# High and low weight words interleaved in a slot, and other filler matmuls ahead of w_up, in a hybrid decoder layer on one core

## The chip, the core and the metric

The kernel runs on one core of a Trainium2 chip. The metric is the device time of one execution in microseconds (us), as the median of several executions. TensorE multiplies, ScalarE (ACT) and VectorE (DVE) prepare operands and evacuate results, SyncE (SP) and GpSimd (POOL) issue the transfers.

## The reference

One layer: an input projection, two kinds of mixing heads (a gated linear recurrence and causal pooling), an output projection, and then the MLP, to which the change belongs. All in float32:

```python
h2 = rmsnorm(x, norm_mlp_g)
f = jax.nn.relu(jnp.einsum('btd,df->btf', h2, w_up))      # w_up   2048 x 8192
x = x + jnp.einsum('btf,fd->btd', f * f, w_down)          # w_down 8192 x 2048
```

512 prompt tokens and 8 sample tokens go through the layer together as 520 columns, in two halves of 260 (HALF).

## The kernel before

To keep float32 accuracy from one-pass matmuls, each operand is split: a high part, rounded to the type float32r, and a low part, the difference. A product is three matmuls: high weights by high data, high weights by low data, low weights by high data.

The two MLP products use a Strassen-like scheme of seven block products (PRODUCTS) in place of eight. For w_up there are 32 turns m (UP_PAIRS), one for each pair of output tiles, each of seven products r; a product has 8 contraction tiles (KP) by three kinds, so 24 matmuls of 128 weight columns by 260 data columns. That is 32 x 7 x 24 = 5376 matmuls. w_down has 48 segments of 1 to 6 contraction tiles (CUTS, SEGMENTS), again seven products each and three kinds, in all 5376 matmuls as well. `product(m, r)` issues them, at L897. In w_up (from turn 1 on) the three kinds of a contraction tile follow one another; in w_down a kind runs over all its tiles before the next one begins.

The weights of a product stand in a slot. There are three slots (SLOTS), used in turn by product number q, at the byte addresses slot_at. `weights_high(q)` on ScalarE (L1180) copies the block's weights, or a sum of two blocks, into the slot's high part; `weights_low(q)` on VectorE (L1823) subtracts that high part from the same weights and writes the slot's low part. VectorE also makes the block sums themselves (`block_sums`, L1800 to L1814), adds up the products and prepares the data of the next stage. A slot is written again as soon as the product that read it is done (semaphore u_used), so both engines run up to two or three products ahead of TensorE. In w_up a slot is 8 KB in each partition: first 4 KB of high words, [8 tiles, 128 columns], then 4 KB of low words. In w_down a part is [6 tiles, 128] and the low one begins at half of D_SLOT.

Ahead of w_up TensorE runs fillers (L905): matmuls whose results nobody reads, into a bank that the first product overwrites, on data that is there already. They are to keep TensorE at work while the first weights are prepared. The list WARM has 14 of 512 columns and 24 of 128. They wait for the evacuation of the stage before and for the first data set (s_hi).

Elsewhere TensorE reads weights without a step as well: w_in and w_out (L698, L701, L704), column sums (L916, L931) and transposes (L948).

Of the kernel before, what the change touches and what calls it, by code (L numbers as in the profile page):

```python
# [27 lines left out]
F32R = mybir.dt.float32r  # L28
# [4 lines left out]
P = 128  # L33
D = 2048
KC = D // P
PROMPT = 512
SAMPLES = 8
TOK = PROMPT + SAMPLES
HALF = TOK // 2
# [13 lines left out]
KP = KC // 2  # L53
# [3 lines left out]
SLOTS, WINDOW, D_SETS = 3, 6, 8  # L57
# [9 lines left out]
A11, S3, A12, A22, S1, S2, S4 = range(FORMS)  # L67
PRODUCT_FORM = (A11, S1, A12, S3, S4, S2, A22)
BANK_A, BANK_C, BANK_B, BANK_D = range(4)
PRODUCT_BANK = (BANK_A, BANK_B, BANK_A, BANK_C, BANK_B, BANK_D, BANK_C)  # L70

WARM = 14 * (512,) + 24 * (128,)
PRODUCT_OPENS = (True, True, False, True, False, True, False)

IN_ORDER, LAST_ORDER = tuple(range(PRODUCTS)), (0, 1, 2, 4, 5, 3, 6)
# [79 lines left out]
D_SLOT = 2 * WINDOW * P * 4  # L155
# [49 lines left out]
def build(nc, x_prompt, x_sample, state_lru_h, state_conv, state_pool, norm_mix_g, w_in, conv_w, conv_b,  # L205
# [3 lines left out]
    with ExitStack() as ctx:  # L209
# [10 lines left out]
        def at_byte(name, offset, shape, dt=F32):  # L220
            return nc.alloc_sbuf_tensor_at(name, shape, dt, offset=arena_at + offset)
# [26 lines left out]
        s_high = [v[:, 0] for v in sets] + [late_high[:, n] for n in range(2)]  # L248
# [6 lines left out]
                    for b, at in enumerate((Y_HIGH_AT + FREE_Y, W_AT))]  # L255
        t_sum = at_byte("t_sum", AUX_AT, [P, KP, P])
        slot_at = (Y_LOW_AT + FREE_Y, Y_LOW_AT + FREE_Y + 2 * KP * P * 4, W_AT + 2 * KP * 256 * 4)
        u_high = [at_byte(f"u_high{b}", at, [P, KP, P], F32R) for b, at in enumerate(slot_at)]
        u_low = [at_byte(f"u_low{b}", at + KP * P * 4, [P, KP, P], F32R) for b, at in enumerate(slot_at)]
        parts = at_byte("product_parts", STAGE_AT + 2 * PAIR_BYTES, [P, 4, HALF])  # L260
        p1_copy, p5_copy, p57, u2 = (parts[:, n] for n in range(4))
        f_out = [at_byte(f"f_out{b}", STAGE_AT + b * PAIR_BYTES, [P, 4, HALF]) for b in range(2)]
# [14 lines left out]
        d_even += [at_byte(f"d_even{b}", at, [P, 2, 256]) for b, at in ((2, AUX_AT), (3, AUX_AT + 2 * SHORT_ROWS))]  # L277
        d_odd += [at_byte(f"d_odd{b}", at, [P, 2, 256]) for b, at in
                  ((2, AUX_AT + SHORT_ROWS), (3, Y_LOW_AT + FREE_Y + 2 * ROWS_BYTES))]
        d_high = [at_byte(f"d_high{b}", at, [P, WINDOW, P], F32R) for b, at in enumerate(slot_at)]  # L280
        d_low = [at_byte(f"d_low{b}", at + D_SLOT // 2, [P, WINDOW, P], F32R) for b, at in enumerate(slot_at)]
        part_out = [at_byte(f"part_out{b}", Y_LOW_AT + D_ROWS + b * PAIR_BYTES, [P, 4, HALF]) for b in range(2)]
        f_in1 = at_byte("f_in1", STAGE_AT, [P, FORMS, HALF])
        x3_at = [slot_at[1] + D_SLOT] + [at + b * PAIR_BYTES for at in (Y_HIGH_AT + FREE_Y, W_AT) for b in range(3)] + [STAGE_AT]
# [17 lines left out]
        ps = ctx.enter_context(nc.psum_tensor("ps", [P, 8, 512], F32))  # L302
# [5 lines left out]
        at = [0]  # L308
# [7 lines left out]
        q = flat[:, 0:2 * TOK].rearrange("p (h t) -> p h t", h=2)  # L316
# [103 lines left out]

        def slot_of(q):
            if q < UP_Q:
                return u_high[q % SLOTS][:], u_low[q % SLOTS][:]
            first, end = SEGMENTS[(q - UP_Q) // PRODUCTS][1:]
            return d_high[q % SLOTS][:, 0:end - first, :], d_low[q % SLOTS][:, 0:end - first, :]

# [258 lines left out]
        def _(pe):  # L685
# [173 lines left out]
            def product(m, r):  # L859
                q = PRODUCTS * m + (LAST_ORDER.index(r) if m == ALL_M - 1 else r)  # L860
                form, bank_at = PRODUCT_FORM[r], 4 * (m % 2) + PRODUCT_BANK[r]
                out = ps[:, bank_at, 0:HALF]
                wh, wl = slot_of(q)
                tiles = [(s_high[k], s_low[k]) for k in range(KP)]
                if m >= UP_PAIRS:
# [34 lines left out]

            pe.wait_ge(pair_evac, 11)
            pe.wait_ge(s_hi, 2)
            for n in WARM:
                x = s_high[0][:, S3:S3 + (2 if n > HALF else 1), 0:min(n, PROMPT // 2)]
                pe.matmul(ps[:, BANK_D, 0:n], s_high[0][:, A11, 0:P], x, start=True, stop=True)  # L905
            for m in range(UP_PAIRS):
                if m == 1:
                    pe.wait_ge(mean_ready, 2)
                for r in range(PRODUCTS):
                    product(m, r)  # L910
                    if m == 0 and r == 2:
                        pe.wait_ge(sq_summed, OUT_PAIRS)
                        pe.wait_ge(pair_evac, 12)
                        for a in range(2):
                            for t in range(2):
                                mm = pe.matmul(ps[:, 4 + a, 0:HALF], ones[:], scratch[:, 2 + t, a * HALF:(a + 1) * HALF],  # L916
                                               start=(t == 0), stop=(t == 1))
# [42 lines left out]
            for m in range(16):  # L960
                turn_back(m)
                if m == LATE_TOTALS:
# [7 lines left out]
                              stop=True).then_inc(half_total, 1)  # L970
# [7 lines left out]
        def _(act):  # L978
# [187 lines left out]
            def weights_high(q):  # L1166

                m, r = divmod(q, PRODUCTS)
                if q < SLOTS:
                    act.wait_ge(unit_used, 158 if q == 0 else 160)  # L1170
                else:
                    act.wait_ge(u_used, q - SLOTS + 1)
                if which_product(q) in (0, 2, 4):
                    if q < UP_Q:
                        act.wait_ge(rows_in[1 if r else 0][m % 2], 16 * (m // 2 + 1))
                    else:
                        act.wait_ge(d_rows_in[1 if r else 0][(m - UP_PAIRS) % 4], 16 * ((m - UP_PAIRS) // 4 + 1))
                if which_product(q) in t_ready:
                    act.wait_ge(t_ready[which_product(q)], m + 1)
                act.activation(slot_of(q)[0], weights_of(q), ACT.Copy).then_inc(u_hi, 1)  # L1180
# [171 lines left out]
        def _(dve):  # L1352
# [463 lines left out]
            def weights_low(q):  # L1816

                m, r = divmod(q, PRODUCTS)
                dve.wait_ge(u_hi, q + 1)
                if which_product(q) in t_ready:  # L1820
                    dve.wait_ge(t_ready[which_product(q)], m + 1)
                high, low = slot_of(q)
                dve.tensor_tensor(low, weights_of(q), high.bitcast(F32), ALU.subtract).then_inc(u_lo, 1)  # L1823
# [248 lines left out]
```

## Time and profile before

| what | value |
|---|---|
| median of 3 executions | 1842.81 us (1841.32 to 1845.66) |
| span of the profiled execution | 1841.4 us |
| TensorE matmul busy | 1812.1 us, 15016 matmuls |
| VectorE busy | 1478.1 us |
| ScalarE busy | 924.6 us |
| GpSimd busy | 132.9 us |

The span runs from the first to the last instruction of the profiled execution; 1.4 us of the median lies around it. Matmuls overlap in the records (one of 260 columns is shown with some 282 ns, but the next starts long before that), so the pace is read from start to start, or as a stretch divided by its matmuls. Weight loads have rows of their own (PEld), and they overlap matmuls.

### The profile page before, as it was taken

The page shows a single profiled execution, that of the slowest core. Times are in us where ns is not written, and L with a number is a line of the kernel's source. Part 1 is how long each engine was busy: PE and PEld are TensorE (multiplying, and loading weights), DVE is VectorE, ACT ScalarE, POOL GpSimd, SP SyncE. Part 2 cuts the span into 40 slices and gives each one's busy share as a digit, 9 for nine tenths or more (in the row PEclk, how much of TensorE's full clock was granted, in tenths as well). Part 3 has the DMA queues.
Part 4 walks back from the last instruction along what each step waited for, and adds up shares of the span by engine and source line. Part 5 has one row for each costly group of instructions (what it writes and reads, how often), then busy time and mean ns, then how long its engine had stood idle before and what let it go on. Part 6 is the DMA issues. An engine that isn't in the chain of part 4 may idle for free. (4 is left out here: it accounts for less than half of the span.)

```text
span 1841.4 us, 38079 instructions
## 1 busy us (share of the span) xinstructions
PE 1812.1 (98%) x15016; PEld 1805.0 (98%) x15016; DVE 1478.1 (80%) x2039; ACT 924.6 (50%) x1322; POOL 132.9 (7%) x224
## 2 busy tenths in 40 slices
PE   7999999999999999999999999899999999999998
PEld 7999999999999999999999999899999999999998
DVE  7777785545488888888888888899888888889897
ACT  6555533333344454454445445555555555556565
POOL 3000000200000000000000000110000000001100
PEclk9999999999999999999999999999999999999999
DMA  8333333344354444544444452788666776767742
GB/s 275 103 92 91 97 98 93 116 152 139 99 171 148 160 146 163 173 135 156 148 161 146 143 173 90 213 233 238 185 179 179 199 181 181 192 168 206 230 114 93
DMA packets 209979, 288.19 MB, mean 157 GB/s; under 512 B 9437, under 2 KB 186089, under 8 KB 209808
## 3 DMA queue, kind: packets, MB, share of 16 engines
q1 hardware_dynamic: 185552, 186.75, 33.0%
q0 software_dynamic: 23984, 99.19, 18.7%
q8 instruction: 107, 1.75, 0.4%
q14 instruction: 48, 0.39, 0.1%
q10 hardware_dynamic: 288, 0.11, 0.0%
HBM read 222.00 MB, written 64.53 MB: 156 GB/s over the span
## 5 line engine op out<-in xcount | busy, mean ns | idle before, releaser
L897 PE MATMUL ps<-forms,u_high 128*128 128x260 f32 x2688 | 490.4, 282 | 0.7 <-DVE product_parts L1833 0.7
L897 PEld LDWEIGHTS ps<-forms,u_high 128*128 128x128 f32 x2688 | 413.0, 188 | 0.9 <-issue 0.9
L897 PE MATMUL ps<-forms,u_low 128*128 128x260 f32 x1344 | 374.8, 282 | 0.6 <-DVE u_low L1823 0.6
L897 PE MATMUL ps<-forms,d_high 128*128 128x260 f32 x2240 | 373.6, 283 | 1.0 <-DVE product_parts L1833 1.0
L897 PEld LDWEIGHTS ps<-forms,d_high 128*128 128x128 f32 x2240 | 314.4, 188 | 1.2 <-ACT d_high L1180 1.1
L897 PE MATMUL ps<-f_forms,d_high 128*128 128x260 f32 x1344 | 265.4, 283 | 4.2 <-ACT d_high L1180 1.6
L897 PEld LDWEIGHTS ps<-forms,u_low 128*128 128x128 f32 x1344 | 250.7, 188 | 0.8 <-DVE u_low L1823 0.8
L1363 DVE TENSOR_TENSOR w_low<-raw,w_high 128x512 fp32r<-128x512 f32 x160 | 109.0, 689 | 137.0 <-ACT w_high L992 135.8
L897 PEld LDWEIGHTS ps<-f_forms,d_high 128*128 128x128 f32 x1344 | 204.9, 188 | 6.7 <-ACT d_high L1180 3.7
L897 PE MATMUL ps<-forms,d_low 128*128 128x260 f32 x1120 | 192.5, 283 | 0.0
L992 ACT ACTIVATE w_high<-raw 128x512 fp32r<-128x512 f32 x160 | 99.4, 628 | 180.7 <-PE ps L704 174.6
L698 PE MATMUL ps<-h_high,w_high 128*128 128x260 f32 x768 | 156.2, 285 | 2.8 <-DVE h_low L1588 1.7
L897 PEld LDWEIGHTS ps<-forms,d_low 128*128 128x128 f32 x1120 | 158.7, 188 | 0.0
L1823 DVE TENSOR_TENSOR d_low<-d_odd,d_high 128x768 fp32r<-128x768 f32 (+4 forms) x144 | 124.5, 865 | 40.1 <-ACT d_high L1180 38.9
L1180 ACT ACTIVATE d_high<-d_odd 128x768 fp32r<-128x768 f32 (+4 forms) x144 | 111.2, 772 | 89.1 <-PE ps L897 85.3
L1180 ACT ACTIVATE u_high<-odd_rows 128x1024 fp32r<-128x1024 f32 x96 | 101.3, 1055 | 107.7 <-PE ps L897 107.4
L701 PE MATMUL ps<-h_low,w_high 128*128 128x260 f32 x768 | 155.3, 284 | 0.0
L704 PE MATMUL ps<-h_high,w_low 128*128 128x260 f32 x768 | 155.0, 283 | 0.0
L1823 DVE TENSOR_TENSOR u_low<-odd_rows,u_high 128x1024 fp32r<-128x1024 f32 x96 | 117.6, 1225 | 45.8 <-ACT u_high L1180 45.8
L897 PE MATMUL ps<-f_forms,d_low 128*128 128x260 f32 x672 | 134.4, 283 | 3.0 <-DVE d_low L1823 3.0
L897 PE MATMUL ps<-forms_high,u_high 128*128 128x260 f32 x448 | 125.9, 283 | 0.0
L897 PE MATMUL ps<-forms_high,u_low 128*128 128x260 f32 x448 | 125.7, 283 | 0.0
(305 smaller groups left out, 3578.5 us busy)
## 6 DMA issues: line engine op xcount, KB each, us to landing
even_rows<-in_w_up_dram SPq DMA_DIRECT2D x32, 1024.0 KB, 5.6
odd_rows<-in_w_up_dram SPq DMA_DIRECT2D x32, 1024.0 KB, 5.8
d_even<-in_w_down_dram SPq DMA_DIRECT2D x33, 768.0 KB, 7.1
d_odd<-in_w_down_dram SPq DMA_DIRECT2D x33, 768.0 KB, 5.2
raw<-in_w_in_dram SPq DMA_DIRECT2D x96, 256.0 KB, 2.7
sums_spill<-part_out POOLq DMA_DIRECT2D x40, 520.0 KB, 5.4
scratch<-f_spill POOLq DMA_DIRECT2D x20, 910.0 KB, 7.1
f_spill<-f_out POOLq DMA_DIRECT2D x32, 520.0 KB, 4.7
```

The source lines that it names most:

```text
L698: pe.matmul(out, wh, high[:, k, a * HALF:(a + 1) * HALF], start=first, stop=False)
L701: pe.matmul(out, wh, low[:, k, a * HALF:(a + 1) * HALF], start=False, stop=False)
L704: mm = pe.matmul(out, wl, high[:, k, a * HALF:(a + 1) * HALF], start=False, stop=last)
L897: mm = pe.matmul(out, w[:, k, :], x[:, form, :], start=(PRODUCT_OPENS[r] and at == 0), stop=at == len(steps) - 1, skip_group_check=True)
L992: act.activation(w_high[:, j % RING].rearrange("p k e -> p (k e)"), raw[:, j % RING, :], ACT.Copy).then_inc(hi_ready, 1)
L1180: act.activation(slot_of(q)[0], weights_of(q), ACT.Copy).then_inc(u_hi, 1)
L1363: dve.tensor_tensor(w_low[:, s].rearrange("p k e -> p (k e)"), raw[:, s, :], w_high[:, s].rearrange("p k e -> p (k e)").bitcast(F32), ALU. ...
L1823: dve.tensor_tensor(low, weights_of(q), high.bitcast(F32), ALU.subtract).then_inc(u_lo, 1)
```

## The change

Two things are changed.

In a slot, the high and the low word of a weight now stand side by side: the slot is [tiles, 128 columns, 2], high is element 0 and low is element 1 of the last axis. The slot's place and size stay. ScalarE writes, VectorE reads and writes, and TensorE loads every second 4-byte word, with a step of 8 bytes, where each ran over neighbouring words before. Data, order, counts and waits of the instructions stay.

The fillers become 42 matmuls instead of 38, all with the same weights as before (the first 128 columns of the first data set): 10 that read one column 260 times (a broadcast), 8 of 260 columns, 6 of 512, 8 of 384 and 10 of 256.

```diff
-WARM = 14 * (512,) + 24 * (128,)
...
-        u_high = [at_byte(f"u_high{b}", at, [P, KP, P], F32R) for b, at in enumerate(slot_at)]
-        u_low = [at_byte(f"u_low{b}", at + KP * P * 4, [P, KP, P], F32R) for b, at in enumerate(slot_at)]
+        u_both = [at_byte(f"u_both{b}", at, [P, KP, P, 2], F32R) for b, at in enumerate(slot_at)]
+        u_high, u_low = ([v[:, :, :, part] for v in u_both] for part in range(2))
...
-        d_high = [at_byte(f"d_high{b}", at, [P, WINDOW, P], F32R) for b, at in enumerate(slot_at)]
-        d_low = [at_byte(f"d_low{b}", at + D_SLOT // 2, [P, WINDOW, P], F32R) for b, at in enumerate(slot_at)]
+        d_both = [at_byte(f"d_both{b}", at, [P, WINDOW, P, 2], F32R) for b, at in enumerate(slot_at)]
+        d_high, d_low = ([v[:, :, :, part] for v in d_both] for part in range(2))
...
-                return u_high[q % SLOTS][:], u_low[q % SLOTS][:]
+                return u_high[q % SLOTS], u_low[q % SLOTS]
...
-            for n in WARM:
-                x = s_high[0][:, S3:S3 + (2 if n > HALF else 1), 0:min(n, PROMPT // 2)]
-                pe.matmul(ps[:, BANK_D, 0:n], s_high[0][:, A11, 0:P], x, start=True, stop=True)
+            first_set = s_high[0].rearrange("p r t -> p (r t)")
+            for times, w, x in (
+                (10, first_set[:, 0:P], first_set[:, HALF:HALF + 1].broadcast_to([P, HALF])),
+                (8, first_set[:, 0:P], first_set[:, 0:HALF]),
+                (6, first_set[:, 0:P], first_set[:, HALF:HALF + 512]),
+                (8, first_set[:, 0:P], first_set[:, HALF:HALF + 384]),
+                (10, first_set[:, 0:P], first_set[:, HALF:HALF + 256]),
+            ):
+                for _ in range(times):
+                    pe.matmul(ps[:, BANK_D, 0:x.shape[-1]], w, x, start=True, stop=True)
```

## Rows read from the trace of the kernel before

**Rows 1.** The page: span, busy time of each engine, granted TensorE clock in 40 slices.

```profile
span 1841.4 us, 38079 instructions
...
PE 1812.1 (98%) x15016; PEld 1805.0 (98%) x15016; DVE 1478.1 (80%) x2039; ACT 924.6 (50%) x1322; POOL 132.9 (7%) x224
...
PEclk9999999999999999999999999999999999999999
```

**Rows 2.** The chain that ended last, in order of time: start, length, what, instructions.

```profile
1254.66 515.82 PE ps L897 x4296
...
1775.73 44.91 PE ps L897 x372
```

**Rows 3.** Waits of TensorE: who for whom, us in total, times, longest.

```profile
PE ps L897 <- DVE d_low L1823: 3.0, 4, 1.5
PE ps L897 <- DVE product_parts L1833: 2.6, 4, 1.0
...
PE ps L897 <- ACT d_high L1180: 1.6, 2, 1.3
```

**Rows 4.** Busy time by stretch, TensorE alone: w_out, w_up, w_down; clock, DMA.

```profile
360.00:500.00 140.00, 140.00 (x1178) 1.00 0.42 137
540.00:1160.00 620.00, 620.00 (x5173) 1.00 0.45 148
1260.00:1740.00 480.00, 480.00 (x4002) 1.00 0.73 195
```

**Rows 5.** Timeline of TensorE over the fillers and w_up's start: start, us, what, idle before.

```profile
510.62 3.40 PE L905 MATMUL ps<-forms 128*128 128x512 f32 x14
...
513.63 3.02 PE L905 MATMUL ps<-forms 128*128 128x512 f32 x25
...
516.49 0.45 PE L897 MATMUL ps<-forms,u_high 128*128 128x260 f32 x2
517.57 0.39 PE L897 MATMUL ps<-forms,u_low 128*128 128x260 f32 x1 [0.64 <-DVE u_low L1823]
```

**Rows 6.** Timeline of TensorE at the end: transposes of 128 columns.

```profile
1828.09 5.44 PE L948 MATMUL ps<-ident,x 128*128 128x128 f32 x48
1833.37 0.27 PE L974 MATMUL ps<-ident,xs_rows 128*128 128x128 f32 x1
```

**Rows 7.** VectorE's groups by line and shape: count, busy us, mean ns, idle before.

```profile
L1823 DVE TENSOR_TENSOR u_low<-even_rows,u_high 128x1024 fp32r<-128x1024 f32 x64 | 77.9, 1217 | 0.0
...
L1823 DVE TENSOR_TENSOR d_low<-d_even,d_high 128x256 fp32r<-128x256 f32 x4 | 1.7, 417 | 0.1
```

**Rows 8.** Two lines of VectorE that read with a step: durations min/median/max.

```profile
L1403 DVE TENSOR_TENSOR rstd<-xs_t,vec x1: 371/371/371, 9.7 to 9.7; 128x128 f32<-128x128 f32 x1
...
L1655 DVE COPY work_area<-work_area x8: 239/258/272, 247.6 to 324.5; 128x120 f32<-128x120 f32 x8
...
L1478 DVE COPY work_area<-work_area x8: 170/174/176, 57.2 to 199.0; 128x24 f32 x6, 128x24 f32<-128x24 f32 x2
```

**Rows 9.** Busy time by stretch, VectorE alone: w_up, change of stage, w_down, final segments.

```profile
540.00:1160.00 620.00, 530.34 (x619) 1.00 0.45 148
1160.00:1260.00 100.00, 89.64 (x148) 1.00 0.83 240
1260.00:1740.00 480.00, 420.10 (x564) 1.00 0.73 195
1740.00:1820.00 80.00, 72.62 (x98) 1.00 0.26 73
```

**Rows 10.** Busy time by stretch, ScalarE alone: w_up and w_down.

```profile
540.00:1160.00 620.00, 308.13 (x373) 1.00 0.45 148
1260.00:1740.00 480.00, 261.33 (x394) 1.00 0.73 195
```

**Rows 11.** ScalarE's groups by line and shape: the high parts of w_up.

```profile
L1180 ACT ACTIVATE u_high<-even_rows 128x1024 fp32r<-128x1024 f32 x64 | 68.0, 1062 | 112.1 <-PE ps L897 111.7 <-DVE even_rows L1804 0.3
```

## The prediction, made before the changed kernel was timed

> **What bounds the kernel now.** I read the page first, then the chain that ended last, then TensorE's waits, then its pace by stretch. The page has TensorE busy for 1812.1 of 1841.4 us at the full granted clock throughout [rows 1]. The chain says the same more sharply: one unbroken piece of L897 holds 515.82 us of w_down, 4296 matmuls that wait for nothing, at 515.82 / 4296 = 120.1 ns each [rows 2]. All waits of L897 for another engine are a few us in total [rows 3]. So the MLP's 10752 matmuls (5376 in w_up, 5376 in w_down) cost 10752 x 120 ns = 1290 us, 70% of the span, and the question about the first edit is whether the 120 ns stay. One nanosecond more or less is 10.8 us.
>
> What makes the 120 ns? By stretch the pace is 620.00 / 5173 = 119.9 ns in w_up, 480.00 / 4002 = 119.9 ns in w_down and 140.00 / 1178 = 118.8 ns in w_out, with the same 260 columns [rows 4]. The fillers separate two costs. Thirteen starts of 512-column fillers lie between 510.62 and 513.63 us, so 231.5 ns each; against 120 ns for 260 columns that is 111.5 / 252 = 0.442 ns a column, 115 ns for 260, and 5 ns that don't depend on the columns. The 24 fillers of 128 columns last from about 513.86 to 516.49 us, 110 ns each, though 128 columns at 0.442 ns would be 57 [rows 5]; transposes of 128 columns have 48 starts in 5.28 us, 110 ns as well [rows 6]. There something else is the limit: I take it to be the weight load that goes with every matmul. So a load takes about 110 ns, it lies beside the 260 columns of the matmul ahead of it, and it has only 10 ns to spare. The change alters what every one of the 10752 loads reads.
>
> **Part 1, loads with a step of 8 bytes.** Removed and added: nothing in count. A load reads the same 128 words, now spread over 1020 bytes where it was 512. No row shows a load with a step, so I bound it. From below: a better coexistence of the two streams that TensorE reads can bring no more than the load's own 110 ns allow, 10 ns x 10752 = 107 us. From above: the nearest row with a step is VectorE's L1403, which reads words 64 bytes apart: 371 ns for 128 elements [rows 8], where neighbouring words would take 417 - 128 x 1.04 = 284 ns (1.04 ns an element from 1217 ns for 1024 and 417 for 256) [rows 7]. That is 0.68 ns on 1.04, a factor of 1.65. A load of 110 x 1.65 = 182 ns would set the pace, 62 ns x 10752 = +670 us; a load at half its pace (220 ns) +1075 us. I take the value in between that TensorE itself shows: its data stream already runs over 260 x 4 = 1040 bytes in 115 ns. A load that runs over 1020 bytes at that pace takes 113 ns, 118 with the fixed 5, and stays under 120. Taken: 0 us, hidden by the 260 columns; if the load passes 120 ns, every nanosecond costs 10.8 us.
>
> A row against this: the spread of the paces themselves, 118.8 in w_out and 119.9 in w_up [rows 4], with reads that differ only in their addresses and order. A layout can move the pace by 1 ns, 11 us, for reasons that I can't see.
>
> The Trainium skill (Advanced Engine Details and Errata, SBUF Cachelines) says that SBUF has lines of 16 bytes, that full speed needs at least two hits on a line, and that an access pattern which touches a new line each time pays. A step of 8 bytes leaves exactly two 4-byte words on a line: by that rule the load costs nothing more and the time stays. L1403 (64 bytes) agrees on the penalty; that two words are enough for TensorE no run here shows. The page TensorE: Matmul & The Clock Gate (Step-by-step) adds that loads and data have separate read ports, so that a load takes nothing from the running matmul; by it neither the second nor the third rival below would exist. The trace neither confirms nor excludes that.
>
> **Part 2, writing the slot with a step.** ScalarE writes 224 + 336 high parts with a step. It is busy for 308.13 of 620 us in w_up and 261.33 of 480 in w_down [rows 10]. With L1403's 0.68 ns an element, a 1024-element part of 1062 ns [rows 11] grows by 0.70 us, seven of them by 4.9 us in a turn of 168 x 120 ns = 20.2 us in which ScalarE is idle for 10: covered. VectorE reads and writes with a step at L1823, and is the tighter one: 530.34 of 620 us in w_up, 420.10 of 480 in w_down [rows 9], so 2.9 us free in a turn. Up to 0.41 us more for each low part is covered. From both sides: 0, since L1655 reads with a step of 32 bytes and has (258 - 174) / (120 - 24) = 0.88 ns an element against L1478 [rows 8], no more than the 1.04 of neighbouring words; and 0.68 ns. An 8-byte step is nearest to the 32-byte row and to no step; I take 0.
>
> **Part 3, the fillers.** Before: 510.62 to 516.49 us, 5.87 us. After, at 0.442 ns a column plus 5: 18 x 120 + 6 x 231.5 + 8 x 175 + 10 x 118 ns = 2.16 + 1.39 + 1.40 + 1.18 = 6.13 us, 0.26 more. What hides it: the first two matmuls of w_up take 0.24 us and then the third waits for u_low until 517.57 us [rows 5]. The cover is 517.57 - 516.49 - 0.24 = 0.84 us. A broadcast that ran at twice the price would add 1.2 us, of which 0.6 us would come out. Taken: 0. The clock has no part in it, since TensorE does not pause either way.
>
> **Sum.** 0 + 0 + 0 us on the span of 1841.4, and 1.4 us around it as now: 1843 us. A run like the present median.
>
> **The rivals.**
> 1. Forecast: the load stays hidden, pace 119.6 to 120.3 ns, 1839 to 1847 us.
> 2. Slower, the load and the data stream get in each other's way. Now the pace stands 10 ns above the bare load while the load runs over 512 bytes; if these 10 ns are what it takes from the stream (or the reverse), a load over twice the bytes takes twice that: up to 10 ns x 10752 = +107 us, 1950 us; half of it 1896. It decides from 120.4 ns on. For: two reads from one memory, and 10 ns that neither explains alone. Against: the excess of the 512-column fillers grows with columns and not with loads.
> 3. Faster, the same 10 ns shrink. A load that covers 1020 bytes beside data that cover 1040 moves at the same pace as they do, where it now moves at half of it and the data keep passing it; if their meetings cost the time, they become fewer. Floor 110 ns: down to 1736 us, half of it 1789. For: the pace differs between layouts by 1 ns already. Against: nothing shows that they meet.
> 4. Slower by far: the load is limited by places read, not words, at 182 to 220 ns: 2510 to 2920 us.
> 5. Slower, VectorE becomes the bound at 0.68 ns an element: 7 x 0.70 = 4.9 us a turn, 2.9 covered, 2.0 x 32 = 64 us in w_up; in w_down 7 x 256 tiles x 128 x 0.68 ns = 156 us against some 80 us of idle time (12.5% of 645): 76 us. 1983 us. It decides above 0.41 us a low part.
>
> **How the numbers follow.** Within 0.2% (3.7 us, about what a measurement of this kernel can tell) means a pace within 0.34 ns, narrow against the 1 ns between layouts; so the forecast is the likeliest single case, but only at 0.33. Rival 2: 0.27; rival 3: 0.26; rival 4: 0.08; rival 5: 0.06. Faster 0.26, same 0.33, slower 0.41. The range leaves out rivals 4 and 5 (0.14) and the outer ends of 2 and 3 (0.03 each): 1795 to 1940 us. The forecast's own range is 1839 to 1847.
>
> **What would show it.** In the trace after: L897 in the unbroken piece of w_down at 120.1 ns a matmul (right), above 120.4 with no waits (rival 2), about 182 or more (rival 4), below 119.7 (rival 3). The low parts at 1217 ns for 1024 elements (part 2 right); at 1.9 us with waits of L897 for L1823, rival 5. The fillers over about 6.1 us and the third matmul of w_up still waiting for u_low (part 3). The broadcast fillers against the 8 of 260 columns tell whether the data's reads set the 0.442 ns. I am wrong above all if the load isn't the hidden partner that the 110 ns rows make it.

## The result, and the profile after

The changed kernel takes 1853.59 us (1852.88 to 1854.74), the kernel before, beside it on the same chip, 1842.35 us (1841.32 to 1845.66). The ratio is 1.0062, 95% interval 1.005 to 1.0074: slower by 11 us. The forecast of 1843 us was too low by that much; the range of 1795 to 1940 us holds the time, the forecast's own range of 1839 to 1847 us doesn't.

In the changed kernel L897 has become L896, the fillers of L905 stand on L911, ScalarE's L1180 on L1186 and VectorE's L1823 on L1829.

The page after (answers to [rows 1]): TensorE is still busy for 98% of the span at the full granted clock. VectorE's busy time is up by 1.0 us, ScalarE's by 42 us.

```profile
PE 1822.6 (98%) x15020; PEld 1816.0 (98%) x15020; DVE 1479.1 (80%) x2039; ACT 966.6 (52%) x1322; POOL 132.9 (7%) x224
...
PEclk9999999999999999999999999999999999999999
```

The long piece of the chain that ended last (answers to [rows 2]; start, length, what, instructions): the same count as before, and longer.

```profile
1259.19 521.16 PE ps L896 x4296
```

521.16 / 4296 = 121.31 ns a matmul, where it was 515.82 / 4296 = 120.07: 1.24 ns more in a piece that waits for nothing.

TensorE by stretch (answers to [rows 4]: w_out, w_up, w_down; us, busy, matmuls, granted clock, DMA share, GB/s):

```profile
360.00:500.00 140.00, 140.00 (x1179) 1.00 0.42 136
540.00:1160.00 620.00, 620.00 (x5125) 1.00 0.44 146
1260.00:1740.00 480.00, 480.00 (x3961) 1.00 0.73 192
```

w_out, whose loads the change leaves alone, has one matmul more in its 140 us than before. w_up goes from 119.85 to 620.00 / 5125 = 120.98 ns, w_down from 119.94 to 480.00 / 3961 = 121.18 ns. TensorE is busy through the whole of both stretches, so the loss stands in the pace itself: 5376 x 1.13 ns + 5376 x 1.24 ns = 12.7 us.

TensorE's waits (answers to [rows 3]: who for whom, us in total, times, longest) are as short as before: 2.4 us for low parts of w_down, 0.3 for high ones, against 3.0 and 1.6. Those for product parts on VectorE have grown from 2.6 to 3.7 us. All waits of L896 together come to 9.1 us, where those of L897 came to 9.4, and no new kind of wait has come.

```profile
PE ps L896 <- DVE product_parts L1839: 3.7, 5, 1.3
PE ps L896 <- DVE d_both L1829: 2.4, 4, 1.5
...
PE ps L896 <- ACT d_both L1186: 0.3, 1, 0.3
```

The timeline over the fillers (answers to [rows 5]):

```profile
508.21 6.20 PE L911 MATMUL ps<-forms 128*128 128x260 f32 x42
514.25 0.41 PE L896 MATMUL ps<-forms,u_both 128*128 128x260 f32 x2
515.17 0.64 PE L896 MATMUL ps<-forms,u_both 128*128 128x260 f32 x3 [0.52 <-DVE u_both L1829]
```

The fillers last from 508.21 to 514.25 us, 6.04 us, and the third matmul of w_up still waits 0.52 us for u_low. In this execution w_up begins at 514.25 us, 2.24 us sooner than in the profiled one of before, because the stages ahead of the fillers, which the change doesn't touch, ended sooner. So 12.7 - 2.2 = 10.5 us, and the spans differ by 1851.9 - 1841.4 = 10.5 us.

The groups by line and shape (count, busy us, mean ns of one, idle before): the weight loads before, at L897,

```profile
L897 PEld LDWEIGHTS ps<-forms,u_high 128*128 128x128 f32 x2688 | 413.0, 188 | 0.9 <-issue 0.9
```

and after, the weight loads, VectorE's low parts (answer to [rows 7]) and ScalarE's high parts (answer to [rows 11]):

```profile
L896 PEld LDWEIGHTS ps<-forms,u_both 128*128 128x128 f32 x4032 | 506.0, 196 | 1.5 <-issue 0.8 <-DVE u_both L1829 0.7
...
L1829 DVE TENSOR_TENSOR u_both<-even_rows,u_both 128x1024 fp32r<-128x1024 f32 x64 | 78.1, 1221 | 0.0
...
L1186 ACT ACTIVATE u_both<-even_rows 128x1024 fp32r<-128x1024 f32 x64 | 74.6, 1165 | 109.1 <-PE ps L896 108.5 <-DVE even_rows L1810 0.6
```

The record of one load was 188 ns before and is 196 ns now. A low part takes 1221 ns (1217 before), a high part 1165 ns (1062 before, +10%).

### The profile page after: what moved, and what is told of

Its sections match the earlier page's. It is cut to its first block and busy times, and to the rows that moved or that the text cites. A ratio compares the mean times of both kernels' runs of the same rounds, so it can differ in the third digit from the quotient of the medians.

```text
span 1851.9 us, 38087 instructions
## 1 busy us (share of the span) xinstructions
PE 1822.6 (98%) x15020; PEld 1816.0 (98%) x15020; DVE 1479.1 (80%) x2039; ACT 966.6 (52%) x1322; POOL 132.9 (7%) x224
## 5 line engine op out<-in xcount | busy, mean ns | idle before, releaser
L896 PE MATMUL ps<-forms,d_both 128*128 128x260 f32 x3360 | 548.2, 284 | 1.0 <-DVE product_parts L1839 1.0
L896 PE MATMUL ps<-forms,u_both 128*128 128x260 f32 x4032 | 527.0, 284 | 1.1 <-DVE product_parts L1839 0.6
L896 PEld LDWEIGHTS ps<-forms,u_both 128*128 128x128 f32 x4032 | 506.0, 196 | 1.5 <-issue 0.8
L896 PEld LDWEIGHTS ps<-forms,d_both 128*128 128x128 f32 x3360 | 477.9, 196 | 1.2 <-ACT d_both L1186 1.2
L896 PE MATMUL ps<-f_forms,d_both 128*128 128x260 f32 x2016 | 396.8, 285 | 7.3 <-DVE d_both L1829 2.4
L896 PEld LDWEIGHTS ps<-f_forms,d_both 128*128 128x128 f32 x2016 | 315.5, 196 | 10.3 <-ACT d_both L1186 4.4
L896 PE MATMUL ps<-forms_high,u_both 128*128 128x260 f32 x896 | 198.5, 284 | 0.0
L1186 ACT ACTIVATE d_both<-d_odd 128x768 fp32r<-128x768 f32 (+4 forms) x144 | 121.4, 843 | 83.7 <-PE ps L896 81.6
L1186 ACT ACTIVATE u_both<-odd_rows 128x1024 fp32r<-128x1024 f32 x96 | 110.3, 1149 | 102.0 <-PE ps L896 102.0
L1829 DVE TENSOR_TENSOR d_both<-d_odd,d_both 128x768 fp32r<-128x768 f32 (+4 forms) x144 | 125.2, 869 | 44.4 <-ACT d_both L1186 42.5
L1829 DVE TENSOR_TENSOR u_both<-odd_rows,u_both 128x1024 fp32r<-128x1024 f32 x96 | 117.8, 1227 | 52.7 <-ACT u_both L1186 52.7
L896 PEld LDWEIGHTS ps<-forms_high,u_both 128*128 128x128 f32 x896 | 158.4, 196 | 0.0
L1186 ACT ACTIVATE u_both<-even_rows 128x1024 fp32r<-128x1024 f32 x64 | 74.6, 1165 | 109.1 <-PE ps L896 108.5
L1186 ACT ACTIVATE d_both<-d_even 128x768 fp32r<-128x768 f32 (+4 forms) x96 | 81.7, 851 | 90.2 <-PE ps L896 87.9
L1186 ACT ACTIVATE d_both<-d_sum 128x768 fp32r<-128x768 f32 (+4 forms) x96 | 81.2, 846 | 90.0 <-PE ps L896 54.8
L896 PE MATMUL ps<-forms_low,u_both 128*128 128x260 f32 x448 | 126.2, 284 | 0.0
L1186 ACT ACTIVATE u_both<-t_sum 128x1024 fp32r<-128x1024 f32 x64 | 74.4, 1163 | 93.3 <-PE ps L896 89.9
```

Source lines behind the costliest of these rows:

```text
L896: mm = pe.matmul(out, w[:, k, :], x[:, form, :], start=(PRODUCT_OPENS[r] and at == 0), stop=at == len(steps) - 1, skip_group_check=True)
```

## The experiments

Theory: the load itself is longer with an 8-byte step, and too near to the 120 ns of the matmul to be hidden. Rivals: loads and data get in each other's way when the loads are stepped (rival 2 of the prediction, called meeting reads below); the stepped writes of ScalarE and VectorE disturb TensorE's reads; the fillers cost something.

**Loads or writes.** Three kernels tell them apart. In the changed kernel both parts of a slot are interleaved for everyone; if only the readers or only the writers go by that order, the high and low words of a slot overlap in other ways, and TensorE must wait for both before it starts. So the control has that wait:

```
...
                 pe.wait_ge(u_hi, q + 1)
+                pe.wait_ge(u_lo, q + 1)
...
```

Its layout is the old one, as one tensor `v` for each slot, whose first half is high and second half low (in w_down the low part stands right behind the high one). The code cuts show the lines that matter; `...` stands for lines left out.

> Control for the next two: the kernel before, with the low parts awaited at the start of each product (TensorE waits for u_lo right after u_hi), and in w_down the low part right behind the high one. Both theories: pace of L897's matmuls 119.9 ns as before; time 1842 to 1848 us, where the extra is the change of stage, in which low parts come late.

Measured: 1847.85 us (1846.56 to 1850.37), 1.0031 of before (1.0021 to 1.004). By stretch and in its waits:

```profile
540.00:1160.00 620.00, 620.00 (x5174) 1.00 0.45 148
1260.00:1740.00 480.00, 478.03 (x3979) 1.00 0.73 194
```
```profile
PE ps L907 <- DVE d_slot L1833: 4.8, 5, 1.6
...
PE ps L907 <- ACT d_slot L1190: 3.8, 6, 0.9
```

The pace is that of before (620.00 / 5174 = 119.83 ns). The early wait costs 5.5 us, of which 4.8 + 3.8 - 3.0 - 1.6 = 4.0 us stand in these two rows against [rows 3]. The next two kernels are compared with this one.

Only the loads are stepped: the control, and in the views that TensorE loads from

```
...
-            return tuple(v[:, o * n * P:(o + 1) * n * P].rearrange("p (k c) -> p k c", c=P) for o in range(2))
+            v = v.rearrange("p (k c o) -> p k c o", c=P, o=2)
+            return tuple(v[:, :, :, o] for o in range(2))
...
```

> As the control, but TensorE alone reads the slot with a step of 8 bytes; ScalarE and VectorE write neighbouring words, so the products are of mixed words. Longer load (a load with a step of 8 bytes takes longer by itself, its record went from 188 to 196 ns, and that alone moved the pace): 121.1 ns, 10752 x 1.2 = 13 us above the control. Writes (the stepped writes of ScalarE and VectorE disturb TensorE's reads): pace 119.9 ns, no more than 2 us from the control.

Measured: 1860.0 us (1859.02 to 1861.95), 1.0094 of before (1.0077 to 1.011), 12.2 us above the control. TensorE by stretch, and two groups:

```profile
540.00:1160.00 620.00, 620.00 (x5125) 1.00 0.44 146
1260.00:1740.00 480.00, 478.15 (x3940) 1.00 0.71 189
```
```profile
L908 PEld LDWEIGHTS ps<-forms,u_slot 128*128 128x128 f32 x4032 | 507.4, 196 | 1.1 <-issue 1.1
...
L1191 ACT ACTIVATE u_slot<-even_rows 128x1024 fp32r<-128x1024 f32 x64 | 68.0, 1062 | 116.3 <-PE ps L908 116.3
```

5125 matmuls in the 620 us of w_up, to the matmul what the changed kernel has, with loads of 196 ns, while ScalarE still writes neighbouring words (1062 ns). ScalarE and VectorE here write in the order of the control, so the stepped loads alone carry the whole loss.

Only the writes are stepped: the control, with a step of 8 bytes in the views that ScalarE and VectorE use (the first pair of lines), and with TensorE's 128 words of a load side by side (the second pair):

```
...
+            v = v.rearrange("p (k c o) -> p k c o", c=P, o=2)
+            return tuple(v[:, :, :, o] for o in range(2))
...
+            v = v.rearrange("p (k o c) -> p k o c", c=P, o=2)
+            return tuple(v[:, :, o, :] for o in range(2))
...
```

> As the control, but ScalarE and VectorE alone write the slot with a step of 8 bytes; TensorE loads neighbouring words, so the products are of mixed words. Longer load: 119.9 ns, within 2 us of the control, ScalarE's high parts still at 1165 ns for 1024. Writes: 121.1 ns, 13 us above the control.

Measured: 1848.97 us (1847.91 to 1849.89), 1.0035 of before (1.0022 to 1.0048): 1.1 us above the control, with overlapping ranges.

```profile
540.00:1160.00 620.00, 620.00 (x5174) 1.00 0.45 148
1260.00:1740.00 480.00, 477.73 (x3975) 1.00 0.73 194
```
```profile
L1192 ACT ACTIVATE u_slot<-even_rows 128x1024 fp32r<-128x1024 f32 x64 | 74.1, 1158 | 107.1 <-PE ps L909 107.1
```

ScalarE pays its 9% here too (1158 ns), and TensorE's pace doesn't notice: 5174 matmuls. The writes are not the cause.

**The two halves of the change.** Before with the new fillers alone, and the new layout with the old fillers.

> The kernel before with the new fillers alone. Forecast of part 3: they cost nothing, the time stays within 2 us of before, pace of L897's matmuls 119.9 ns. Rival: the order of the code or the later start costs up to 2 us.

Measured: 1842.38 us (1840.41 to 1845.61), ratio 1.0007 (0.9998 to 1.0017). w_up, with as many matmuls as before; w_down has its 4002 as well:

```profile
540.00:1160.00 620.00, 620.00 (x5173) 1.00 0.45 148
```

> The interleaved slots with the old fillers. All of the change's cost should stand here: 1853 to 1855 us, pace 121.1 ns.

Measured: 1854.81 us (1854.41 to 1856.14), ratio 1.0072 (1.0055 to 1.0089). w_up has 5125 matmuls in its 620.00 us, as in the changed kernel.

The fillers are worth nothing that can be measured, the layout everything.

**A step twice as long.** The loads of the stepped-load kernel, over two tiles at a time, with 16 bytes from word to word (an odd last tile keeps 8):

```
...
+            v4 = v[:, 0:n // 2 * 4 * P].rearrange("p (k c o) -> p k c o", c=P, o=4) if n > 1 else None
...
```

> As the control, but TensorE loads words with a step of 16 bytes (two tiles of a slot taken together; an odd last tile with a step of 8), so the products are of mixed words. Longer load: it grows with the places that are read, so the pace leaves the 260 columns behind: 140 to 220 ns, 2050 to 2900 us. Meeting reads (the load takes time from the running matmul only where the two streams meet): the bytes spanned double once more, another 1 to 3 ns, 1855 to 1890 us.

Measured, in one execution: 3054.55 us, above the 2050 to 2900 us expected.

```profile
540.00:1160.00 620.00, 620.00 (x2641) 1.00 0.24 77
```

620.00 / 2641 = 234.8 ns a matmul at the full granted clock. From 8 to 16 bytes the pace nearly doubles, and the next run shows a bare load of 233 ns at 16 bytes: there the pace follows the load. What rival 4 of the prediction described is real, one step further out.

**The price of one load.** Before, with its fillers replaced by blocks of ten matmuls of 128 columns whose weights come with a step of 4, 8, 16 and 32 bytes (then 260 and 512 columns):

```
...
+            for i in range(10):
+                pe.matmul(ps[:, BANK_D, 0:128], first_set[:, 0:256:2], first_set[:, 1040:1168], start=True, stop=True)
...
```

> The kernel before, with fillers that measure: blocks of matmuls whose weights are read with steps of 4, 8, 16 and 32 bytes, beside 128 columns, one column 260 times (broadcast), 260 and 512 columns. Longer load: beside 128 columns 111 ns at a step of 4, 118 to 120 at 8, far more at 16 and 32; broadcast 113, then 118 to 120; 260 columns 119, then 120 to 122; 512 columns 231 at both, since the load is well hidden there. Meeting reads (the load and the data's reads hold each other up): 111 at both steps beside 128 columns, 113 at both beside the broadcast, but 231 and then 233 or more at 512. The time of the whole is some 8 us longer for the longer fillers.

The one execution took 1857.63 us, 16 us above before, where some 8 were expected. Timeline of TensorE (start, us, what): L905 has 4 bytes, L907 8, L909 16, L911 32; L913 is the first block of 260 columns, with one column read 260 times. L919, L921 and L923 have 260 columns of data with 4, 8 and 16 bytes in the weights. The start of a block less that of the one before it, over ten, is the spacing.

```profile
508.73 1.23 PE L905 MATMUL ps<-forms 128*128 128x128 f32 x10
509.79 1.35 PE L907 MATMUL ps<-forms 128*128 128x128 f32 x10
510.98 2.49 PE L909 MATMUL ps<-forms 128*128 128x128 f32 x10
513.31 2.60 PE L911 MATMUL ps<-forms 128*128 128x128 f32 x10
515.71 2.48 PE L913 MATMUL ps<-forms 128*128 128x260 f32 x10
...
521.76 1.38 PE L919 MATMUL ps<-forms 128*128 128x260 f32 x10
522.98 1.36 PE L921 MATMUL ps<-forms 128*128 128x260 f32 x10
524.18 2.51 PE L923 MATMUL ps<-forms 128*128 128x260 f32 x10
```

The spacing is (510.98 - 509.79) / 10 = 119 ns at 8 bytes, 233 at 16, 240 at 32; the first block, whose start overlaps the stage ahead, is better taken from the run below. This answers the step that the prediction left to bounds: the load is 118 to 119 ns at 8 bytes. Beside 260 columns the blocks make 122 ns at 4 bytes and 120 at 8, and the last seven spacings of each are 120 ns: here a stepped load costs nothing, where 120 to 122 had been expected of a longer one. The blocks of 512 columns gave no clear answer: 8 matmuls came at 229 ns and then at 233, which is what meeting reads would make; but blocks of 512 columns with plain weights differ among themselves by as much (231.5 in the kernel before [rows 5], 233.5 below). The next kernel asks again, with longer blocks.

**Load against data.** Before, with longer blocks: 43 matmuls of 512 and of 384 columns, 81 of 260 columns over four data addresses in turn, 25 of 128, each with a step of 4 and then of 8 bytes in the weights (the last block has 12). In the blocks of 512, 384 and 128 columns every matmul reads its data at the same address.

> The kernel before, with longer blocks of measuring fillers: weights with a step of 4 and of 8 bytes beside 512, 384 and 260 columns (the last with four data addresses in turn), and with steps of 4, 8 and 12 bytes beside 128. A load that is only longer (112 and 118 ns when bare, from the run before) is hidden with room beside 512 and 384 columns: the same at both steps within 0.5 ns (230 and 176), and only beside 260 some 1 ns more. If the two streams of reads hold each other up, 512 and 384 grow as well, by 1 ns or more. At 12 bytes, between one and two words in a 16-byte piece, the bare load should stand between 118 and 234 ns. The time of the whole is some 55 us longer.

The one execution took 1902.46 us, 60 us above before, where some 55 were expected. Timeline of TensorE, and its granted clock:

```profile
509.02 10.20 PE L905 MATMUL ps<-forms 128*128 128x512 f32 x43
519.06 10.19 PE L907 MATMUL ps<-forms 128*128 128x512 f32 x43
529.09 7.62 PE L909 MATMUL ps<-forms 128*128 128x384 f32 x43
536.55 7.62 PE L911 MATMUL ps<-forms 128*128 128x384 f32 x43
544.00 9.89 PE L913 MATMUL ps<-forms 128*128 128x260 f32 x81
553.73 10.02 PE L915 MATMUL ps<-forms 128*128 128x260 f32 x81
563.58 2.91 PE L917 MATMUL ps<-forms 128*128 128x128 f32 x25
566.32 3.12 PE L919 MATMUL ps<-forms 128*128 128x128 f32 x25
569.28 4.85 PE L921 MATMUL ps<-forms 128*128 128x128 f32 x25
```
```profile
509.00:572.00 63.00, 63.00 (x402) 1.00 0.18 59
```

| columns | load with 4-byte step | with 8-byte step |
| --- | --- | --- |
| 512 | (519.06 - 509.02) / 43 = 233.5 ns | (529.09 - 519.06) / 43 = 233.3 ns |
| 384 | 173.5 ns | 173.3 ns |
| 260 | 9.73 / 81 = 120.1 ns | 9.85 / 81 = 121.6 ns |
| 128 | 2.74 / 25 = 109.6 ns | 2.96 / 25 = 118.4 ns |

With 384 and 512 columns, a stepped load costs nothing on the mean. With 128 columns the bare load is 9 ns longer (7 by the starts inside the blocks, 111.6 and 118.5 ns). With 260 columns, where load and data are nearly equal, 1.5 ns come out, and the MLP shows 1.13 and 1.24.

The table doesn't decide between the theory and rival 2, though, since the row of 260 differs from the two above it in the data's addresses as well: it has four in turn, they have one. No run has 384 or 512 columns with changing addresses. The single spacings (whole ns, from the traces) show that the addresses matter. With four of them the plain block settles to 119, 120, 120, 121 and over again, the stepped one to 119, 125, 120, 122, 120, 126, 116, 126. With one address beside 260 columns, a stepped load costs nothing (L921 of the run before, and L925 and L927 of the next one). And stepped loads move single starts of the data even beside 512 columns: after the first ones, the plain spacings are 233 and 234, the stepped ones run from 230 to 236, with the same mean.

The first starts of the last block, with 12 bytes, stand 173 to 174 ns apart. The granted clock stayed at 1.00 (2.4 GHz) from 509 to 572 us.

**What sets the data's pace.** Before, with blocks of twelve matmuls of 260 columns: L905 plain, L913 with one weight column read 128 times (broadcast), L917 and L919 with a step of 8 and 16 bytes in the data, L921 with the data shifted by one word, L923 with the weights shifted by one word, L925 and L927 with stepped weights from an even and an odd word. The blocks left out or not named change the PSUM bank (L907), the weights' or the data's address, or have 128 columns beside broadcast weights (L915). All but the one that changes the data's address read their data at one address.

> The kernel before, with fillers that measure what the 260 columns cost: the same bank or two banks in turn, one weight address or two in turn, one data address or four in turn, weights broadcast from one column (with 260 and with 128 columns), data with steps of 8 and 16 bytes, data and weights shifted by 4 bytes, and the weights of a stepped load at an even and an odd word. If the reads of the data set the 119 ns (the changed kernel's broadcast fillers stood at 113), a step in the data makes it more, about 230 at 8 bytes; broadcast weights leave it at 119. If the load sets it, broadcast weights bring it to 113 or less. Two banks in turn, if they explain w_out's 118.8, take 1 ns off. Even or odd word: no difference.

```profile
510.21 1.60 PE L905 MATMUL ps<-forms 128*128 128x260 f32 x12
511.64 1.60 PE L907 MATMUL ps<-forms 128*128 128x260 f32 x12
...
515.95 1.59 PE L913 MATMUL ps<-forms 128*128 128x260 f32 x12
517.38 1.45 PE L915 MATMUL ps<-forms 128*128 128x128 f32 x12
518.67 2.98 PE L917 MATMUL ps<-forms 128*128 128x260 f32 x12
521.47 3.03 PE L919 MATMUL ps<-forms 128*128 128x260 f32 x12
524.30 1.67 PE L921 MATMUL ps<-forms 128*128 128x260 f32 x12
525.81 1.60 PE L923 MATMUL ps<-forms 128*128 128x260 f32 x12
527.25 1.61 PE L925 MATMUL ps<-forms 128*128 128x260 f32 x12
528.70 1.60 PE L927 MATMUL ps<-forms 128*128 128x260 f32 x12
530.14 0.40 PE L897 MATMUL ps<-forms,u_high 128*128 128x260 f32 x2
```

The one execution took 1857.16 us. Plain 119.2 ns; broadcast weights 119.2 as well, but a load of broadcast weights is hardly shorter (107.5 ns in L915), so that block doesn't tell which of the two sets the pace; data with 8 bytes 233.3, with 16 bytes 235.8, shifted by a word 125.8 (123.6 without the first spacing); weights shifted by a word 120.0; stepped weights 120.8 and 120.0. Two PSUM banks in turn, expected to take 1 ns off if they explain w_out's pace, made 120.0 and took nothing off. A block's mean resolves about 1 ns, but single spacings say more: in L927, with stepped weights, all are 120 ns, in L925 all from the third on are 119 or 120, and in L923, with weights that aren't stepped, all from the second on are 120. So a load of 118.4 ns is hidden wholly under 260 columns that always come from the same address. The data of the MLP change their address from one matmul to the next.

## Why the prediction was wrong, and where it was right

The stated range holds the time because it was made wide enough for most of rivals 2 and 3, and not because the forecast's mechanism came true: its own 1839 to 1847 us was missed by 6.6 us. That the time lies in the range is luck as far as the mechanism goes.

**What bounds the kernel** held. The loss stands wholly in the unbroken matmuls of w_up and w_down, and the price list held too: 10752 matmuls turn 1.2 ns into some 12.7 us.

**Part 1 is the step that failed**, and within it these words: "118 with the fixed 5, and stays under 120. Taken: 0 us, hidden by the 260 columns". The size of the load was right (118 forecast; 118.4 measured). What was mis-sized is the term that follows from it: 0 us taken, 12.7 us measured. A cover of 1.6 ns, the difference of two means, held in the blocks with one data address and not in the MLP, whose single spacings scatter by more. Counting the spacings of matmul starts in w_up (all turns but the first, whole ns) in both traces shows that scatter:

```
ns       114-115  116-117  118-119  120-121  122-123  124-125  126-130
before       121      432     1673     1903      762      221       95
after         15      356      988     1691     1300      685      172
```

The whole distribution has moved up. It isn't just that spacings shorter than the load were cut off: lifting each one before that is under 118.4 ns to 118.4 would add 0.28 ns on the mean of 5207, a quarter of the measured 1.13, and after, spacings of 115 to 117 ns are still there. Nor does the scatter of the plain spacings foretell it: in the block with four data addresses they settle to 119 to 121 ns, all above 118.4, and 1.5 ns come out all the same. Shown is that the stepped loads alone do it, that the bare load is longer by 7 to 9 ns, and that nothing comes out where the data keep one address, beside 260, 384 or 512 columns. How a load whose mean is shorter than the matmul's adds another 0.85 ns stays open; what the runs show of it is that it takes data whose addresses change.

The prediction had the warning in hand: its own paragraph on "the spread of the paces themselves" priced 1 ns at 11 us, which is nearly what came. It stood as a remark beside the sum; the margin should have been set against that 1 ns and priced.

The covering pace from which Part 1 took its 113 ns fits further than one step: 128 words over 16 bytes each would be 2048 bytes at 0.442 ns for 4, 226 ns, with the fixed 5 231, and 233 was measured. At 32 bytes it fails (240 measured, not 458), and for the plain load too: 512 bytes would make 57 ns, 62 with the fixed 5, where about 110 stand. So that it gave 118 at 8 bytes is in part luck. A count of 16-byte pieces fits all the stepped loads: 64, 96, 128 and 128 pieces at 8, 12, 16 and 32 bytes make 1.85, 1.80, 1.82 and 1.88 ns a piece; the 32 pieces of a plain load would be some 59 ns, so there the load's own 110 ns hold. By that reading an 8-byte step is just where the pieces become the limit (64 x 1.83 = 117 ns). It describes these blocks; no run looked at the cause.

The Trainium skill (Advanced Engine Details and Errata, SBUF Cachelines) gives lines of 16 bytes and says that at least two hits on a line are needed. The pieces of 16 bytes agree with the line. The prediction read it as two being enough; that holds for the load to within 118.4 against 109.6 to 111.6 ns, and not for the data: two words on a line doubled their time (233.3 against 119.2 ns).

**Part 2** was right for the time. VectorE took 1221 ns for 1217, so rival 5 (1983 us) has no footing. ScalarE paid 0.10 us for a high part, well under the 0.70 us that its idle time had room for, 42 us of busy time in all; with the writes alone stepped, 1.1 us came out, within the spread of the control.

**Part 3** was right: 6.04 us where 6.13 stood, hidden by the wait for u_low as said, and the fillers alone make 1.0007. The broadcast fillers came every 113 ns and the 8 of 260 columns every 119 (starts in the trace after), so the data's reads do count in the 0.442 ns; 113 is near the bare load of 110 to 112 ns, and how far below it the data alone would come can't be seen. The remark that the clock has no part since TensorE does not pause holds for these fillers, whose granted clock stayed at 1.00, but not in general (last section).

**The rivals.** Rival 1, the forecast, fell: 121.3 ns where it gave 119.6 to 120.3. Rival 2's side came true ("from 120.4 ns on"), and 1853.6 us lies within its span up to 1950. Its mechanism is neither shown nor refuted: doubling the bytes was to take up to 10 ns a matmul, 1.1 to 1.2 came; nothing came out beside 384 and 512 columns, but these read their data at one address, where nothing comes out beside 260 either; and a load that the data hold up, in place of the reverse, would be covered there. Blocks of 384 and 512 columns with changing addresses would tell; no run has them. Rival 3 fell: both stretches of the MLP came slower. Rival 4 needs 16 bytes from word to word (3054.55 us). Of the three chances, 0.41 for slower was the largest, and what came is near the small end of rival 2. On separate ports the Trainium skill (TensorE: Matmul & The Clock Gate, Step-by-step) says that a load takes no read bandwidth from the running matmul. The blocks with one data address agree: 173.3 ns for 173.5, 233.3 for 233.5. The 121.6 for 120.1 with changing addresses leave it open. It doesn't make a load free that is nearly as long as the matmul.

No run here points to a version that is faster than the kernel before; a layout with longer pieces of each part side by side wasn't tried.

## What to carry to other kernels

When two streams run side by side and the hidden one comes within a few per cent of the other, don't count on the cover: here it held with data at one address and was gone with changing ones, though the means hadn't crossed. Before a layout change, measure the bare load with the new step in a block of matmuls with few columns, and the pair in a block of some 80 with the real column count and with data addresses that change as they do in the kernel; a block with one address would have said here that the change is free. Both go where a kernel has fillers anyway. Which side pays for a stepped layout is found by stepping readers and writers separately, with a control for the wait that this needs.

## What the runs showed of the hardware that was not expected

- A stepped data stream costs far more than a stepped load: 260 columns take 233.3 ns with 8 bytes from word to word, 235.8 with 16, against 119.2. A load at 8 bytes takes 118.4 against some 110.
- Stepped loads beside 260 columns: 120.0 ns a matmul when all data come from one address, 121.6 when four addresses take turns, against 120.0 and 120.1 with plain loads.
- Data that begin one word further on take 123.6 to 125.8 ns for 260 columns, weights that do so 120.0.
- ScalarE's write with an 8-byte step costs 10% (1062 to 1165 ns for 1024 elements), VectorE's read and write 0.3%.
- In the kernel with blocks of load prices TensorE never paused, and yet its granted clock was 0.50 (1.2 GHz) from 515.2 to 518.6 us, behind matmuls of 128 columns that from 510.98 us on came only every 233 to 240 ns. In the kernel of load against data it was 0.50 as well, behind matmuls of 128 columns of which the last came every 174 ns, in its last fillers and the start of w_up; there hardly a transfer ran (DMA share 0.01), so the transfers aren't what both have in common. In each, the view from that run:

```profile
515.20:518.60 3.40, 3.40 (x16) 0.50 1.04 380
```
```profile
572.30:579.00 6.70, 6.70 (x32) 0.50 0.01 2
```

The 16-byte kernel, with 260 columns every 235 ns, kept 1.00 throughout w_up and w_down, and the fillers of the kernel before, 24 of 128 columns every 110 ns, kept 1.00 too.
